# A hybrid attention block on one core: the rotary key and the first split moved in among the query projections

## The chip, the cores and the metric

The kernel runs on one core of one Trainium2 chip. The metric is the device time of one execution in microseconds: 716.95 us, the median of 3 runs (716.85 to 717.15). The profile below is of one further execution of 716.98 us.

A core has five engines with a queue each, and an engine works its queue strictly in order: TensorE (PE, matmuls; PEld is its weight load), VectorE (DVE), ScalarE (ACT), GpSimd (POOL) and SyncE (SP, which issues most transfers). They wait for each other by counting semaphores only.

## The reference

One layer on 512 tokens of width 2048, in float32. What matters here is the first half:

```python
h = rms_norm(x, norm_in_w)
proj = jnp.einsum('bsd,dc->bsc', h, w_in)
a_q, a_k, a_v, a_g, b_cq, b_ckv, b_kr, b_g = split_columns(proj)

qa = apply_rope(a_q.reshape(bsz, seq, A_HEADS, A_HEAD_DIM), cos_a, sin_a)
ka = apply_rope(a_k.reshape(bsz, seq, A_KV_HEADS, A_HEAD_DIM), cos_a, sin_a)
out_a = swa_sink_attention(qa, ka, va, sinks_a) * jax.nn.silu(a_g)
...
kb_rope = apply_rope(b_kr[:, :, None, :], cos_b, sin_b)[:, :, 0, :]
out_b = mla_attention(qb_nope, qb_rope, kb_nope, kb_rope, vb) * jax.nn.silu(b_g)
x = x + jnp.einsum('bsc,cd->bsd', jnp.concatenate([out_a, out_b], axis=-1), w_out)
return rms_norm(x, final_norm_w)
```

Mixer A is a windowed attention of 16 heads of 64 (1024 query columns `a_q`), with a sink per head. Mixer B is a latent attention of 8 heads whose keys share one rotary part, `b_kr`, of 64 columns.

## The kernel before, in words

Every product is made of three matmuls of split operands: a float32 tile is split into a high part (ScalarE, a copy to the rounded type) and a low part (GpSimd for the weights, VectorE for most else: value less high part), and `three` adds high x high, low x high and high x low into one PSUM bank.

The weights come as 110 chunks of 128x1024 in one stream, in the order in which TensorE takes them. A chunk has three stations: a raw buffer (two of them, `w_raw`, filled by SyncE's transfers, each of which waits until the low part of the chunk two before is made), and its high and low parts (four buffers each, `w_hi` and `w_lo`). ScalarE may write the high part of chunk c when `w_used` says that TensorE has begun chunk c - 3, that is ended chunk c - 4; GpSimd follows with the low part. ScalarE does this three chunks ahead (`AHEAD`), in a loop over the chunks of the first half.

The projections are made transposed: a bank holds 128 output columns for all 512 tokens. `columns` (L952; the matmuls themselves are in `three`, L946, L949 and L950) takes for one chunk and one tile two of the 16 slices of the width, so 6 matmuls; four tiles use a chunk, so 24 matmuls, and a tile is complete after eight chunks. The order is: K, V and the kv latent (8 chunks, banks 0 to 3), the query latent (8, banks 4 to 7), mixer A's queries (16 chunks: tiles 0 to 3 in banks 0 to 3, then tiles 4 to 7 in banks 4 to 7, with some transposes and sums for the norms after the fourth), the rotary key of mixer B (2 chunks of 24 matmuls, one tile, written twice over so that it fills 128 rows, in bank 3), then the gates (32 chunks, four turns of eight, banks 0 to 3). A gate turn also carries one quarter of mixer A: in half chunk `hf` TensorE does scores, transposes of the probabilities and products as the tables `AT_SCORES`, `AT_TRANSPOSE` and `AT_PV` say. In the first turn the first score stands at `hf` 4, so behind two gate chunks; it writes bank 4.

VectorE takes the banks out. For a rotary tile `rotate_terms` multiplies the bank by the cosines (L628) and four quarters of 32 rows by the sines (L631), after which the bank is free (`proj_evac`, or `gate_evac` for the key); an add makes the tile (L688 for queries, L694 for the key). It then splits the key (L735, L737), and with ScalarE (L377, L388, L382) the operands of mixer A's first turn: K (low part L740), queries (low part L752), V (L745).

What sets the order around the change is the code itself, engine by engine. On VectorE: eight query tiles, the key, the key's split, the low parts of K and of the first turn's queries, then the first maxima. On ScalarE the first turn's high parts stand behind the whole loop over the chunks, and wait until mixer A's K and all eight query tiles are rotated. On TensorE the fourth tile of the first gate chunk waits for `gate_evac` 4, the key taken out of bank 3; the first score waits for `a_q_lo`, the queries' low part.

Of the kernel before, what the change touches and what calls it, by code (L numbers as in the profile page):

```python
# [14 lines left out]
P = 128  # L15
# [20 lines left out]
QA0 = CQ0 + 8  # L36
KR0 = QA0 + 16
GT0 = KR0 + 2
PB0 = GT0 + 32
# [5 lines left out]

T_CQ, T_QA, T_KR, T_GT = 4, 8, 16, 17
T_PB = T_GT + 16
# [33 lines left out]
def build(nc, w_stream, x_t, x_nat, gains, final_w, tables, out):  # L81
    with ExitStack() as ctx:
# [228 lines left out]
        def _(act):  # L311
# [41 lines left out]

            for c in range(GT0):
                if c + 2 < 8:
                    x_parts(c + 2)
                high_part(c + AHEAD, c + AHEAD)
                if c == CQ0:
                    root(1, B[7][:, :], D_MODEL)
                if c == QA0:  # L360

                    act.wait_ge(proj_evac, T_QA)
                    act.activation(sq[:, 0, :], ckv[:, :, :].rearrange("p a b -> p (a b)"), ACT.Square).then_inc(squares, 1)
                    act.activation(sq[:, 1, :], cq[:, 0:2, :].rearrange("p a b -> p (a b)"), ACT.Square).then_inc(squares, 1)
                    act.wait_ge(norm_sum, 1)
                    act.activation(acc[:, :], cq[:, 2:4, :].rearrange("p a b -> p (a b)"), ACT.Square).then_inc(squares, 1)
                if c == QA0 + 4:
                    root(2, B[4][:, :], KV_LORA)
                    act.wait_ge(norm_recip, 2)
                    root(3, B[5][:, :], Q_LORA)  # L370
                    act.wait_ge(lat_scaled, 1)
                    act.activation(ckv_hi[:, :, :], ckv[:, :, :], ACT.Copy).then_inc(lat_hi, 1)


            def a_split_k(t):
# [8 lines left out]
            def a_split_q(t):  # L384
                act.wait_ge(a_scores, 4 * t)
                for e in range(2):
                    h = slice(64 * e, 64 * e + 64)
                    act.activation(qs[h, :, :, e, :], mixed[h, 2 * t:2 * t + 2, :].rearrange("p m (c q) -> p m c q", q=CHUNK), ACT.Copy)\  # L388
                        .then_inc(a_q_hi, 1)

            def a_exps(t, u):
# [20 lines left out]

            act.wait_ge(a_zeroed, 1)
            act.wait_ge(v_kept, 1)
            act.wait_ge(rotated, 9)
            a_split_k(0)
            a_split_q(0)
            a_split_v(0)
            for t in range(4):
                for hf in range(17):  # L420
                    if hf in AT_TRANSPOSE[t]:
                        a_pt_high(t, AT_TRANSPOSE[t][hf])
                    if hf in AT_PV[t]:
# [5 lines left out]
                    if hf == Q_SPLIT_AT and t < 3:  # L429
                        if t == 1:  # L430
# [152 lines left out]
        def _(dve):  # L583
# [93 lines left out]
            ins.then_inc(v_kept, 1)  # L677

            dve.wait_ge(norm_total, 3)
# [3 lines left out]
            dve.sem_inc(gate_evac, 3)  # L683
            for m in range(A_TILES):
                dve.wait_ge(proj_done, T_QA + 1 + m)
                dve.wait_ge(rotated, 1 + m)
# [6 lines left out]
            dve.wait_ge(lat_scaled, 2)  # L693
            dve.tensor_tensor(t3[:, :], t1[:, :], t2[:, :], ALU.add).then_inc(rotated, 1)  # L694


# [36 lines left out]

            dve.wait_ge(rotated, 10)
            dve.tensor_copy(kr_hi[:, :], t3[:, :]).then_inc(lat_hi, 1)  # L735
            dve.wait_ge(lat_hi, 2)
            dve.tensor_tensor(kr_lo[:, :], t3[:, :], kr_hi[:, :].bitcast(F32), ALU.subtract).then_inc(lat_lo, 1)  # L737
            def a_split_k(t):
# [204 lines left out]
        def _(pe):  # L943
# [51 lines left out]

            for s in range(16):
                first = s < 8
                pe.wait_ge(w_lo_ready, QA0 + s + 1)
                for ct in range(4):
                    if s == 0:  # L1000
                        pe.wait_ge(proj_evac, ct + 1)
                    if s == 8 and ct == 0:
                        pe.wait_ge(norm_root, 3)
                        pe.wait_ge(v_kept, 1)
                    columns(QA0 + s, (0, 1, 2, 3) if first else (4, 5, 6, 7), (ct,), (2 * (s % 8), 2 * (s % 8) + 1), ct == 0)
                if s == 3:
                    pe.wait_ge(proj_evac, T_QA)
                    pe.wait_ge(tables_landed, 48)
# [5 lines left out]
                    pe.wait_ge(norm_sum, 3)  # L1014
                    pe.matmul(B[5][:, :], ones[:, :], sq[:, 0, 0:SEQ], start=True, stop=True).then_inc(norm_total, 1)
            pe.wait_ge(proj_evac, T_QA + 4)
# [21 lines left out]
            def a_transpose(t, u):  # L1038
                slot = u % 2
                pe.wait_ge(a_probs, A_QUADS * t + u + 1)  # L1040
                pe.wait_ge(a_pt_lo, A_QUADS * t + u + 1)
                for k in range(4):
                    ins = pe.transpose(B[6][:, P * k:P * k + P], pa[:, slot, k, :], ident[:, :])
                ins.then_inc(a_turned, 1)

            def a_product(t, i):
                pe.wait_ge(a_pt_lo, A_QUADS * t + i + 2)
                pe.wait_ge(a_out, A_QUADS * t + i + 1)
                if i == 0:
                    pe.wait_ge(a_kv_lo, t // 2 * 2 + 2)  # L1050
# [7 lines left out]
            for t in range(4):  # L1058
                for hf in range(16):
# [4 lines left out]
                    if hf in AT_SCORES[t]:  # L1064
                        if AT_SCORES[t][hf] == 0:
                            pe.wait_ge(proj_evac, T_KR)
                            pe.wait_ge(a_q_lo, t + 1)
                            pe.wait_ge(a_kv_lo, t // 2 * 2 + 1)
# [162 lines left out]
def laid_out_weights(w_in, w_q_b, w_kv_b, w_out):  # L1231

    def cols(*parts):
        return np.concatenate(parts, axis=1)

    def chunked(w, ks):
# [6 lines left out]
    a_q, a_k, a_v, a_g, b_cq, b_ckv, b_kr, b_g = (w_in[:, o[i]:o[i + 1]] for i in range(8))  # L1243
    stream = [chunked(cols(a_k, a_v, b_ckv), 2), chunked(b_cq, 2), chunked(a_q[:, 0:SEQ], 2), chunked(a_q[:, SEQ:], 2),
              chunked(cols(b_kr, b_kr), 8)]
    for t in range(4):
# [55 lines left out]
```

## Time and profile before

| | |
|---|---|
| median of 3 runs | 716.95 us |
| the profiled execution | 716.98 us |
| its span in the profile | 715.0 us |
| TensorE busy | 683.7 us, 96% of the span |
| GpSimd, VectorE, ScalarE busy | 321.6, 316.6, 303.2 us |
| TensorE waiting for others | six waits, the longest in total 9.4 us |
| granted TensorE clock, mean | 0.996 |

The span runs from the first to the last instruction in the record; 1.98 us of the execution lie around it. Times of rows are microseconds from the span's start. Matmuls overlap: one lasts about 0.39 us, and the next begins after about 0.23, so the pace is read from the starts. In a timeline a bracket behind a row says how long the engine was idle before it, and who ended that.

### The profile page before, as it was taken

The numbers are of one execution on the slowest core, as the hardware profiler recorded it, in microseconds if no ns is written. First come the engines' busy times: TensorE is split into PE (matmuls) and PEld (weight loads), VectorE is DVE, ScalarE is ACT, GpSimd is POOL, SyncE is SP. The second block draws the span as 40 slices with busy tenths as digits, with TensorE's granted clock in tenths as the row PEclk, the third lists the DMA queues.
The fourth block names the chain that finished last, engine by engine and source line by source line (L and its number), as shares of the span: only waits on it lengthen the run. The fifth ranks groups of instructions, "written<-read, shape, count | busy, mean of one in ns | idle before, by whom it ended". The sixth has DMA issues, their size and how long they took to land.

```text
span 715.0 us, 9017 instructions
## 1 busy us (share of the span) xinstructions
PE 683.7 (96%) x3282; PEld 567.6 (79%) x3282; DVE 316.6 (44%) x515; ACT 303.2 (42%) x573; POOL 321.6 (45%) x150
## 2 busy tenths in 40 slices
PE   5999999999979999999999997999999999999995
PEld 4888887888858888888888786878778888888884
DVE  6957120980693553543443576776852110100013
ACT  6722232212124564564464475566653141322233
POOL 3654443444433233433443335545675275464630
PEclk9999999999999999999999999999999999999999
DMA  8632222333221122212322312210121932232215
GB/s 286 218 125 98 103 88 89 89 97 110 88 88 61 60 89 89 88 60 89 96 81 89 119 59 89 89 61 29 60 60 60 352 119 89 88 117 88 89 48 217
DMA packets 21588, 73.47 MB, mean 103 GB/s; under 512 B 2352, under 2 KB 2480, under 8 KB 21424
## 3 DMA queue, kind: packets, MB, share of 16 engines
q1 hardware_dynamic: 18144, 66.07, 27.2%
q10 hardware_dynamic: 3408, 6.90, 2.7%
q8 instruction: 25, 0.41, 0.2%
q14 instruction: 11, 0.09, 0.0%
HBM read 68.77 MB, written 4.19 MB: 102 GB/s over the span
## 4 chain that ended last, share of the span: by engine, by line
issue 40%; PE 32%; POOL 18%; DVE 5%; ACT 3%; DMA 1%; POOLq 0%; SPq 0%; DVEq 0%; ACTq 0%
POOL w_lo L244 18%; PE bank L946 10%; PE bank L950 10%; PE bank L949 10%; DVE t L811 1%; DVE pb L852 1%; PE bank L1142 1%; DVE st_b L844 1%; DMA xs<-x_t 1%; DVE ptb_lo L857 1%; ACT pb L475 1%; PE bank L1132 0%; PE bank L1133 0%; DMA w_raw<-w_stream 0%; ACT x_hi L323 0%
## 5 line engine op out<-in xcount | busy, mean ns | idle before, releaser
L244 POOL TENSOR_TENSOR w_lo<-w_raw,w_hi 128x1024 fp32r<-128x1024 f32 x109 | 266.4, 2448 | 324.3 <-ACT w_hi L317 323.7
L946 PE MATMUL bank<-x_hi,w_hi 128*128 128x512 f32 x520 | 204.9, 394 | 2.9 <-DVE t L631 2.9
L317 ACT ACTIVATE w_hi<-w_raw 128x1024 fp32r<-128x1024 f32 x110 | 116.1, 1058 | 210.0 <-PE bank L946 190.7
L950 PE MATMUL bank<-x_lo,w_hi 128*128 128x512 f32 x520 | 202.9, 390 | 0.0
L949 PE MATMUL bank<-x_hi,w_lo 128*128 128x512 f32 x520 | 202.5, 389 | 0.0
L946 PEld LDWEIGHTS bank<-x_hi,w_hi 128*128 128x128 f32 x520 | 97.8, 188 | 23.3 <-DVE t L631 3.3
L950 PEld LDWEIGHTS bank<-x_lo,w_hi 128*128 128x128 f32 x520 | 97.6, 188 | 20.7
L949 PEld LDWEIGHTS bank<-x_hi,w_lo 128*128 128x128 f32 x520 | 97.7, 188 | 19.5 <-issue 0.5
L946 PE MATMUL bank<-w_hi,mx_hi 128*128 128x512 f32 x256 | 101.0, 394 | 0.0
L949 PE MATMUL bank<-w_hi,mx_lo 128*128 128x512 f32 x256 | 100.0, 391 | 0.0
L950 PE MATMUL bank<-w_lo,mx_hi 128*128 128x512 f32 x256 | 99.9, 390 | 0.0
L920 DVE TENSOR_TENSOR y<-bank,y 128x512 f32<-128x512 f32 (+1 forms) x16 | 11.1, 692 | 126.8 <-PE bank L950 126.8
L950 PEld LDWEIGHTS bank<-w_lo,mx_hi 128*128 128x128 f32 x256 | 48.1, 188 | 10.3
L946 PEld LDWEIGHTS bank<-w_hi,mx_hi 128*128 128x128 f32 x256 | 48.1, 188 | 10.1 <-POOL w_lo L244 0.3
L949 PEld LDWEIGHTS bank<-w_hi,mx_lo 128*128 128x128 f32 x256 | 48.1, 188 | 9.8
L475 ACT ACTIVATE pb<-bank,st_b 128x128 f32<-128x128 f32 (+3 forms) x32 | 16.9, 528 | 36.5 <-DVE st_b L844 31.8
L397 ACT ACTIVATE pa<-bank,st_a 128x128 f32<-128x128 f32 x64 | 22.7, 366 | 22.2 <-DVE st_a L708 22.1
L731 DVE TENSOR_TENSOR mixed<-bank,o_low 64x256 f32<-64x256 f32 x32 | 13.5, 422 | 33.0 <-ACT o_low L411 32.7
L631 DVE TENSOR_TENSOR t<-bank,sin_r 32x512 f32<-32x512 f32 x40 | 27.5, 687 | 0.5
L723 DVE TENSOR_TENSOR pta_lo<-bank,pta_hi 128x512 fp32r<-128x512 f32 x16 | 11.1, 692 | 33.0 <-ACT pta_hi L404 32.9
L1142 PE MATMUL bank<-ident,pb 128*128 128x128 f32 x80 | 15.0, 286 | 9.4 <-DVE ptb_lo L857 9.4
L606 DVE SCALAR_TENSOR_TENSOR x_lo<-xs,gain,x_hi 128x512 fp32r<-128x512 f32 x16 | 21.6, 1388 | 3.7 <-ACT x_hi L323 3.7
(177 smaller groups left out, 911.1 us busy)
## 6 DMA issues: line engine op xcount, KB each, us to landing
w_raw<-w_stream SPq DMA_DIRECT2D x110, 512.0 KB, 3.3
xs<-x_t SPq DMA_DIRECT2D x8, 512.0 KB, 4.4
y<-x_nat ACTq DMA_DIRECT2D x4, 1024.0 KB, 9.1
out<-y SPq DMA_DIRECT2D x8, 512.0 KB, 3.6
fw<-final_w ACTq DMA_DIRECT2D x1, 1024.0 KB, 15.6
cos_b<-tables ACTq DMA_DIRECT2D x2, 256.0 KB, 2.7
sin_b<-tables ACTq DMA_DIRECT2D x2, 256.0 KB, 2.9
cos_r<-tables ACTq DMA_DIRECT2D x1, 256.0 KB, 3.5
```

The lines of the kernel that those rows point to most:

```text
L244: pool.tensor_tensor(w_lo[:, s % HL, :], w_raw[:, s % RAW, :], w_hi[:, s % HL, :].bitcast(F32), ALU.subtract)\
L317: act.activation(w_hi[:, s % HL, :], w_raw[:, s % RAW, :], ACT.Copy).then_inc(w_hi_ready, 1)
L397: act.activation(pa[:, slot, k, :], B[4 + slot][:, P * k:P * k + P], ACT.Exp, bias=st[:, 1, k:k + 1], scale=A_SCALE, accum_out=st[:, 3, k: ...
L475: act.activation(pb[:, u % 4, 0:n], B[4 + u % 2][:, 0:n], ACT.Exp, bias=st_b[:, u % 4, 0:1], accum_out=st_b[:, u % 4, 2:3]).then_inc(b_exp, 1)
L606: ins = dve.scalar_tensor_tensor(out=x_lo[:, k, :], in0=xs[:, j % 2, SEQ * h:SEQ * h + SEQ], scalar=g_in[:, k:k + 1], op0=ALU.mult, in1=x_ ...
L631: ins = dve.tensor_tensor(t2[32 * q:32 * q + 32, :], src[32 * o:32 * o + 32, :], sin[32 * q:32 * q + 32, :], ALU.mult)
L723: dve.tensor_tensor(pta_lo[:, :], B[6][:, :], pta_hi[:, :].bitcast(F32), ALU.subtract).then_inc(a_pt_lo, 1)
L731: ins = dve.tensor_tensor(out_e, by_head[h, e], o_low[h, :, :, :], ALU.add)
L946: ins = pe.matmul(dst, ah, bh, start=start, stop=False)
L949: pe.matmul(dst, al, bh, start=False, stop=False)
L950: return pe.matmul(dst, ah, bl, start=False, stop=stop)
L1142: ins = pe.transpose(B[6][:, P * kt:P * kt + P], pb[:, w % 4, P * kt:P * kt + P], ident[:, :])
```

## The change

The instructions are the same; their order is not.

- The weight stream: the rotary key's two chunks stand behind the first six query chunks instead of behind all sixteen. Chunk numbers (`KR0`, `GT0`) and the semaphore counts (`T_KR`, `T_QA`) follow.
- TensorE: after query chunk 5 it projects the key, into bank 4 instead of bank 3. Query chunks 6 to 12 go as before, and the second four tiles wait in bank 4 until the key is out. The last three query chunks (`QA_LAST` = 13) are run tile by tile: all three chunks for tile 4, then for tile 5, 6 and 7. The first of them is released at its first matmul, the other two when the fourth tile begins on them.
- VectorE: the key's rotation and split stand ahead of all query tiles. Query tiles 0 to 3 are turned, then the low parts of K and of the first turn's queries are made, then tiles 4 to 7 are turned.
- ScalarE: the first turn's high parts are made inside the loop over the chunks (`SPLIT_A_AT`, at query chunk 14 by number, behind the high part of chunk 33), once the first two query tiles are rotated.
- The first turn's scores, first transposition and first product now wait (`proj_evac`) until VectorE has taken tiles 4 to 7 out of the banks that they write.

```diff
-KR0 = QA0 + 16
-GT0 = KR0 + 2
+KR_AT = 6
+QA_LAST = 13
+SPLIT_A_AT = QA0 + 14
+KR0 = QA0 + KR_AT
+GT0 = QA0 + 16 + 2
...
-T_CQ, T_QA, T_KR, T_GT = 4, 8, 16, 17
+T_CQ, T_KR, T_QA, T_GT = 4, 8, 9, 17
...
                 high_part(c + AHEAD, c + AHEAD)
+                if c == SPLIT_A_AT:
+                    act.wait_ge(a_zeroed, 1)
+                    act.wait_ge(v_kept, 1)
+                    act.wait_ge(rotated, 4)
+                    a_split_k(0)
+                    a_split_q(0)
+                    a_split_v(0)
...
-            act.wait_ge(a_zeroed, 1)
-            act.wait_ge(v_kept, 1)
-            act.wait_ge(rotated, 9)
-            a_split_k(0)
-            a_split_q(0)
-            a_split_v(0)
             for t in range(4):
...
+            dve.wait_ge(proj_done, T_KR + 1)
+            dve.wait_ge(rotated, 1)
+            rotate_terms(B[4], cos_r, sin_r, T_KR + 1)
+            dve.wait_ge(lat_scaled, 2)
+            dve.tensor_tensor(t3[:, :], t1[:, :], t2[:, :], ALU.add).then_inc(rotated, 1)
+            dve.wait_ge(rotated, 2)
+            dve.tensor_copy(kr_hi[:, :], t3[:, :]).then_inc(lat_hi, 1)
...
-            dve.wait_ge(proj_done, T_KR + 1)
-            dve.wait_ge(rotated, 1 + A_TILES)
-            rotate_terms(B[3], cos_r, sin_r, 4, gate_evac)
...
+            for m in range(4):
+                turn_queries(m)
             a_split_k(0)
             a_split_q(0)
+            for m in range(4, A_TILES):
+                turn_queries(m)
             for t in range(4):
...
-            for s in range(16):
+            for s in range(QA_LAST):
                 first = s < 8
-                pe.wait_ge(w_lo_ready, QA0 + s + 1)
+                if s == KR_AT:
+                    pe.wait_ge(norm_root, 2)
+                    for kr in range(2):
+                        pe.wait_ge(w_lo_ready, KR0 + kr + 1)
+                        columns(KR0 + kr, (4,), (0,), tuple(range(8 * kr, 8 * kr + 8)), True, width=P)
...
+                        pe.wait_ge(proj_evac, T_KR + 1)
...
+            for ct in range(4):
+                for s in range(QA_LAST, 16):
+                    c = QA0 + s + 2
+                    if ct == 0:
+                        pe.wait_ge(w_lo_ready, c + 1)
+                    columns(c, (4, 5, 6, 7), (ct,), (2 * (s % 8), 2 * (s % 8) + 1), ct == (0 if s == QA_LAST else 3))
             pe.wait_ge(proj_evac, T_QA + 4)
-            for s in range(2):
-                pe.wait_ge(w_lo_ready, KR0 + s + 1)
-                columns(KR0 + s, (3,), (0,), tuple(range(8 * s, 8 * s + 8)), True, width=P)
...
+                if t == 0 and u < 2:
+                    pe.wait_ge(proj_evac, T_QA + 5 + u)
```

VectorE's order before, from the turn of the last query tile to the first score's maxima (`t_86` and `t_87` are the two halves of a rotation, `t_88` the rotated key):

```order
L628 TENSOR_TENSOR t_86<-bank,cos_r 128x512 [waits rotated,proj_done]
L631 TENSOR_TENSOR t_87<-bank,sin_r 32x512 x4
L694 TENSOR_TENSOR t_88<-t_86,t_87 128x512 [waits lat_scaled,gate_evac]
L735 CAST kr_hi<-t_88 128x512 [waits rotated]
L737 TENSOR_TENSOR kr_lo<-t_88,kr_hi 128x512 [waits lat_hi]
L740 TENSOR_TENSOR ks_lo<-k_dup,ks_hi 128x512 [waits a_kv_hi]
L752 TENSOR_TENSOR qs<-mixed,qs 64x16x64 [waits a_q_hi] x2
L702 TENSOR_REDUCE st_a<-bank 128x4 [waits a_scores]
```

The same engine in the changed kernel, first where the key now stands (behind the copies of V, ahead of the first query tile):

```order
L682 COPY v_f<-bank 128x512
L634 TENSOR_TENSOR t_86<-bank,cos_r 128x512 [waits rotated,proj_done]
L637 TENSOR_TENSOR t_87<-bank,sin_r 32x512 x4
L689 TENSOR_TENSOR t_88<-t_86,t_87 128x512 [waits lat_scaled,proj_evac]
L691 CAST kr_hi<-t_88 128x512 [waits rotated]
L693 TENSOR_TENSOR kr_lo<-t_88,kr_hi 128x512 [waits lat_hi]
L697 MEMSET ks_hi 128x64 [waits lat_lo,norm_total]
```

The key has moved ahead of eight turns. And where the split now stands, between the turn of tile 3 and that of tile 4 in the changed kernel:

```order
L705 TENSOR_TENSOR mixed<-t_86,t_87 128x512 [waits proj_evac]
L746 TENSOR_TENSOR ks_lo<-k_dup,ks_hi 128x512 [waits a_kv_hi]
L758 TENSOR_TENSOR qs<-mixed,qs 64x16x64 [waits a_q_hi] x2
L634 TENSOR_TENSOR t_86<-bank,cos_r 128x512 [waits rotated,proj_done]
L637 TENSOR_TENSOR t_87<-bank,sin_r 32x512 x4
```

What now stands directly ahead of the first maxima is the turn of tile 7, not the split.

TensorE's order before, at the end of the queries (with buffer numbers: the last matmuls of tile 7 in bank 7, then the key in bank 3):

```order
L949 MATMUL bank7<-x_hi_49,w_lo_59 128x512
L950 MATMUL bank7<-x_lo_50,w_hi_58 128x512
L946 MATMUL bank3<-x_hi_49,w_hi_58 128x512 [waits w_lo_ready,proj_evac]
L949 MATMUL bank3<-x_hi_49,w_lo_59 128x512
L950 MATMUL bank3<-x_lo_50,w_hi_58 128x512
```

and in the changed kernel, where the last query chunk's tile 7 is followed by the first gate chunk in bank 0:

```order
L959 MATMUL bank7<-x_hi_49,w_lo_59 128x512
L960 MATMUL bank7<-x_lo_50,w_hi_58 128x512
L956 MATMUL bank0<-x_hi_49,w_hi_58 128x512 [waits w_lo_ready,gate_evac,consts_set,proj_evac]
L959 MATMUL bank0<-x_hi_49,w_lo_59 128x512
L960 MATMUL bank0<-x_lo_50,w_hi_58 128x512
```

The 48 matmuls of the key are gone from this place, and the gates follow the queries directly.

## Rows read from the trace of the kernel before

**Rows 1.** The page's first section: busy us (share), instructions.
```profile
PE 683.7 (96%) x3282; PEld 567.6 (79%) x3282; DVE 316.6 (44%) x515; ACT 303.2 (42%) x573; POOL 321.6 (45%) x150
```
**Rows 2.** TensorE's waits: waiting line, releaser, us in total, times, longest.
```profile
PE bank L1142 <- DVE ptb_lo L857: 9.4, 11, 3.7
PE bank L972 <- ACT x_hi L323: 7.4, 1, 7.4
PE bank L946 <- DVE t L631: 2.9, 1, 2.9
PE bank L1030 <- DVE qs L752: 2.2, 1, 2.2
...
PE bank L1043 <- DVE pa L718: 0.6, 1, 0.6
```
**Rows 3.** TensorE's timeline, first wait: start, us, instruction, count, [idle before].
```profile
195.78 0.39 PE L946 MATMUL bank<-x_hi,w_hi 128*128 128x512 f32 x1
...
202.35 0.39 PE L950 MATMUL bank<-x_lo,w_hi 128*128 128x512 f32 x1
205.61 0.50 PE L946 MATMUL bank<-x_hi,w_hi 128*128 128x512 f32 x1 [2.87 <-DVE t L631]
```
**Rows 4.** TensorE's timeline, second wait, first transposition, second turn's first score.
```profile
212.34 0.39 PE L950 MATMUL bank<-x_lo,w_hi 128*128 128x512 f32 x1
214.95 0.30 PE L1030 MATMUL bank<-ks_hi,qs 128*128 128x128 f32 x1 [2.22 <-DVE qs L752]
...
215.91 0.48 PE L946 MATMUL bank<-x_hi,w_hi 128*128 128x512 f32 x1
...
224.20 0.60 PE L1043 MATMUL bank<-ident,pa 128*128 128x128 f32 x4
...
260.66 0.22 PE L1030 MATMUL bank<-ks_hi,qs 128*128 128x128 f32 x1
...
261.54 0.48 PE L946 MATMUL bank<-x_hi,w_hi 128*128 128x512 f32 x1
```
**Rows 5.** VectorE's timeline, from the values' copies to the first probabilities.
```profile
139.52 1.28 DVE L676 COPY v_f<-bank 128x512 f32<-128x512 f32 x2
...
183.74 0.69 DVE L628 TENSOR_TENSOR t<-bank,cos_r 128x512 f32<-128x512 f32 x1 [24.19 <-PE bank L950]
...
188.07 0.69 DVE L628 TENSOR_TENSOR t<-bank,cos_r 128x512 f32<-128x512 f32 x1
...
195.93 1.71 DVE L688 TENSOR_TENSOR mixed<-t,t 128x512 f32<-128x512 f32 x1
...
202.77 2.79 DVE L631 TENSOR_TENSOR t<-bank,sin_r 32x512 f32<-32x512 f32 x4
...
206.78 2.78 DVE L737 TENSOR_TENSOR kr_lo<-t,kr_hi 128x512 fp32r<-128x512 f32 x1
209.49 2.88 DVE L740 TENSOR_TENSOR ks_lo<-k_dup,ks_hi 128x512 fp32r<-128x512 f32 x1
212.39 2.45 DVE L752 TENSOR_TENSOR qs<-mixed,qs 64x1024 fp32r<-64x1024 f32 x2
...
220.64 0.69 DVE L718 TENSOR_TENSOR pa<-pa,st_a 128x512 f32<-128x512 f32 x1
```
**Rows 6.** ScalarE's timeline, end of the query chunks and the first turn's split.
```profile
193.55 1.06 ACT L317 ACTIVATE w_hi<-w_raw 128x1024 fp32r<-128x1024 f32 x1 [4.38 <-PE bank L946]
202.13 0.63 ACT L377 ACTIVATE ks_hi<-k_dup 128x512 fp32r<-128x512 f32 x1 [7.52 <-DVE mixed L688]
...
204.81 0.63 ACT L382 ACTIVATE va<-v_f 128x512 fp32r<-128x512 f32 x1
```
**Rows 7.** GpSimd's timeline, the low parts of weights in the same stretch.
```profile
194.69 2.40 POOL L244 TENSOR_TENSOR w_lo<-w_raw,w_hi 128x1024 fp32r<-128x1024 f32 x1 [3.04 <-ACT w_hi L317]
206.47 5.35 POOL L244 TENSOR_TENSOR w_lo<-w_raw,w_hi 128x1024 fp32r<-128x1024 f32 x2 [9.38 <-ACT w_hi L317]
```
**Rows 8.** The page's DMA issues: queue, count, KB each, us to landing.
```profile
w_raw<-w_stream SPq DMA_DIRECT2D x110, 512.0 KB, 3.3
```

More of the change, by code:

```diff
@@ L352, in root @@
                 act.activation(t2[:, :], total, ACT.Sqrt, bias=eps[:, :], scale=1.0 / width).then_inc(norm_root, 1)
[L354 to L372, printed above, removed]
             def a_split_k(t):
@@ L389, in a_split_q @@
                         .then_inc(a_q_hi, 1)
+            for c in range(GT0):
+                if c + 2 < 8:
+                    x_parts(c + 2)
+                high_part(c + AHEAD, c + AHEAD)
+                if c == SPLIT_A_AT:
[5 more added lines that the diff above has]
+                    a_split_v(0)
+                if c == CQ0:
+                    root(1, B[7][:, :], D_MODEL)
+                if c == QA0:
+                    act.wait_ge(proj_evac, T_KR)
+                    act.activation(sq[:, 0, :], ckv[:, :, :].rearrange("p a b -> p (a b)"), ACT.Square).then_inc(squares, 1)
+                    act.activation(sq[:, 1, :], cq[:, 0:2, :].rearrange("p a b -> p (a b)"), ACT.Square).then_inc(squares, 1)
+                    act.wait_ge(norm_sum, 1)
+                    act.activation(acc[:, :], cq[:, 2:4, :].rearrange("p a b -> p (a b)"), ACT.Square).then_inc(squares, 1)
+                if c == QA0 + 4:
+                    root(2, B[4][:, :], KV_LORA)
+                    act.wait_ge(norm_recip, 2)
+                    root(3, B[5][:, :], Q_LORA)
+                    act.wait_ge(lat_scaled, 1)
+                    act.activation(ckv_hi[:, :, :], ckv[:, :, :], ACT.Copy).then_inc(lat_hi, 1)
             def a_exps(t, u):
@@ L429, in _ @@
                     if hf == Q_SPLIT_AT and t < 3:
+                        if t == 0:
+                            act.wait_ge(rotated, 2 + A_TILES)
                         if t == 1:
@@ L677, in _ @@
             ins.then_inc(v_kept, 1)
+            dve.wait_ge(proj_done, T_KR + 1)
[5 more added lines that the diff above has]
+            dve.tensor_copy(kr_hi[:, :], t3[:, :]).then_inc(lat_hi, 1)
+            dve.wait_ge(lat_hi, 2)
+            dve.tensor_tensor(kr_lo[:, :], t3[:, :], kr_hi[:, :].bitcast(F32), ALU.subtract).then_inc(lat_lo, 1)
             dve.wait_ge(norm_total, 3)
@@ L682, in _, with turn_queries @@
             dve.memset(ks_lo[:, 0:CHUNK].bitcast(F32), 0.0).then_inc(a_zeroed, 1)
-            dve.sem_inc(gate_evac, 3)
-            for m in range(A_TILES):
+            dve.sem_inc(gate_evac, 4)
+            def turn_queries(m):
                 dve.wait_ge(proj_done, T_QA + 1 + m)
-                dve.wait_ge(rotated, 1 + m)
+                dve.wait_ge(rotated, 2 + m)
                 rotate_terms(B[m], cos_r, sin_r, T_QA + 1 + m)
                 dve.tensor_tensor(mixed[:, m, :], t1[:, :], t2[:, :], ALU.add).then_inc(rotated, 1)
-            dve.wait_ge(proj_done, T_KR + 1)
-            dve.wait_ge(rotated, 1 + A_TILES)
-            rotate_terms(B[3], cos_r, sin_r, 4, gate_evac)
-            dve.wait_ge(lat_scaled, 2)
-            dve.tensor_tensor(t3[:, :], t1[:, :], t2[:, :], ALU.add).then_inc(rotated, 1)
             def a_maxima(t, u):
@@ L732, in a_take @@
                 ins.then_inc(a_out, 1)
[L734 to L737, printed above, removed]
             def a_split_k(t):
@@ L994, in _ @@
                     columns(CQ0 + s, (4, 5, 6, 7), (ct,), (2 * s, 2 * s + 1), ct == 0)
-            for s in range(16):
+            for s in range(QA_LAST):
                 first = s < 8
-                pe.wait_ge(w_lo_ready, QA0 + s + 1)
+                if s == KR_AT:
[3 more added lines that the diff above has]
+                        columns(KR0 + kr, (4,), (0,), tuple(range(8 * kr, 8 * kr + 8)), True, width=P)
+                c = QA0 + s + (2 if s >= KR_AT else 0)
+                pe.wait_ge(w_lo_ready, c + 1)
                 for ct in range(4):
@@ L1004, in _ @@
                         pe.wait_ge(v_kept, 1)
-                    columns(QA0 + s, (0, 1, 2, 3) if first else (4, 5, 6, 7), (ct,), (2 * (s % 8), 2 * (s % 8) + 1), ct == 0)
+                        pe.wait_ge(proj_evac, T_KR + 1)
+                    columns(c, (0, 1, 2, 3) if first else (4, 5, 6, 7), (ct,), (2 * (s % 8), 2 * (s % 8) + 1), ct == 0)
                 if s == 3:
-                    pe.wait_ge(proj_evac, T_QA)
+                    pe.wait_ge(proj_evac, T_KR)
                     pe.wait_ge(tables_landed, 48)
@@ L1041, in a_transpose @@
                 pe.wait_ge(a_pt_lo, A_QUADS * t + u + 1)
+                if t == 0 and u == 0:
+                    pe.wait_ge(proj_evac, T_QA + 7)
                 for k in range(4):
@@ L1048, in a_product @@
                 pe.wait_ge(a_out, A_QUADS * t + i + 1)
+                if t == 0 and i == 0:
+                    pe.wait_ge(proj_evac, T_QA + 8)
                 if i == 0:
@@ L1065, in _ @@
                         if AT_SCORES[t][hf] == 0:
-                            pe.wait_ge(proj_evac, T_KR)
                             pe.wait_ge(a_q_lo, t + 1)
@@ L1243, in laid_out_weights @@
     a_q, a_k, a_v, a_g, b_cq, b_ckv, b_kr, b_g = (w_in[:, o[i]:o[i + 1]] for i in range(8))
-    stream = [chunked(cols(a_k, a_v, b_ckv), 2), chunked(b_cq, 2), chunked(a_q[:, 0:SEQ], 2), chunked(a_q[:, SEQ:], 2),
-              chunked(cols(b_kr, b_kr), 8)]
+    first_q = chunked(a_q[:, 0:SEQ], 2)
+    stream = [chunked(cols(a_k, a_v, b_ckv), 2), chunked(b_cq, 2), first_q[:KR_AT], chunked(cols(b_kr, b_kr), 8), first_q[KR_AT:],
+              chunked(a_q[:, SEQ:], 2)]
     for t in range(4):
```

1 line of the change is left out of this document (added).

## The prediction, made before the changed kernel ran

> **What bounds the kernel now.** I read the page's first section, then TensorE's own list of waits, then its timeline round the two waits that lie in the stretch the diff touches, and last VectorE's, ScalarE's and GpSimd's rows there. TensorE is busy for 96% of the span [rows 1], and between its stops the 128x512 matmuls start at one pace: 30 of them from 195.78 to 202.35, so 29 steps of 0.2266 us [rows 3]. Nothing else is near that share. So time can only come from TensorE's stops. The list has six [rows 2]; the 7.4 us (start of the kernel), the 9.4 and two short ones belong to code whose work the diff leaves alone. Two remain. The 2.9 us: after the matmul that starts at 202.35 the next would start at 202.58, and starts at 205.61 [rows 3]. That is the first gate chunk's fourth tile, which needs bank 3, and bank 3 holds the rotary key until VectorE has rotated it (its four quarter multiplies run from 202.77 to 205.56) [rows 5]. The 2.2 us: after 212.34 the next would start at 212.57, and the first score starts at 214.95 [rows 4], when VectorE ends the second low part of the first turn's queries (212.39 + 2.45 = 214.84) [rows 5]. Both have one source: VectorE turns four query tiles from 183.74 on (before which it sat idle for 24.19 us), then the key, then splits key and queries, all in one queue [rows 5]; ScalarE's share of the split stood idle for 7.52 us until the last turn was done [rows 6].
>
> **The change part by part.** Durations are those of the profiled execution: 716.98 us, that is its span of 715.0 and 1.98 round it; the median shown is 716.95, so the two are one number here.
>
> *What goes.* First wait: 205.61 - 202.58 = 3.03. Second: 214.95 - 212.57 = 2.38. After each restart TensorE is a little slow: the 30 matmuls from 205.61 to 212.34 take 6.73 where 29 steps of the pace are 6.57, so 0.16 [rows 3, 4]; the first score with its mask takes 215.91 - 214.95 = 0.96, and the next turn's, entered without a wait, 261.54 - 260.66 = 0.88, so 0.08 [rows 4]. Together 5.65.
>
> *What is added on TensorE.* No instruction: 24 matmuls a chunk before and after, in another order. The gates' first matmul thus stands where it stood, at 202.58 - 18 x 0.2266 = 198.50. Two things in the new order aren't in the old one. A tile now gets 18 matmuls in a row into one bank instead of 6. The rows before have both sides of that: the key put 48 in a row into bank 3 (187.62 to 198.50, the first part of the 30 in [rows 3]), and queries and gates change bank every 6; the pace is the same 0.23 in either. I take 0; from below and above it is the 0.01 by which starts are rounded, over 72 matmuls at most 0.7 either way if it were on each. And three chunks must lie ready at once, since the last three queries start at 198.50 - 72 x 0.2266 = 182.18 and the second and third of them are wanted 1.36 and 2.72 later.
>
> *Weights.* In the trace a chunk's high part starts at 193.55, 0.49 after TensorE began the chunk that frees its buffer (198.50 - 5.44 = 193.06), the low part starts at 194.69 and ends at 197.09 [rows 6, 7]: 4.03 from release to ready. The last query chunk is released when TensorE begins the chunk just ahead of the three, at 182.18 - 5.44 = 176.74, so ready at 180.8 and wanted at 184.9. The gates' second chunk is released only at the fourth tile, at 182.18 + 60 x 0.2266 = 195.78, ready at 199.81, wanted at 198.50 + 5.44 = 203.94: 4.1 to spare. The third is released at 197.14, its low part follows that one on GpSimd, 202.2, wanted after 210. The fourth's transfer starts when the second's raw buffer is free (199.8), 3.3 to land [rows 8], 1.06 and 2.40 for the parts, about 207, wanted at 215.7. So 0.
>
> *The key.* Its two chunks run from 133.24 to 144.12. VectorE has by then ended the copies of the values (139.52 + 1.28) [rows 5], rotates at 144.3 for 0.69 + 2.79, and bank 4 is free at 147.8; the queries need it at 198.50 - 8 x 5.44 = 155.0. The rest took 4.0 (205.56 to 209.56, a stretched low part in it) and ends about 151.8, and four turns of 4.33 (183.74 to 188.07 is one) end near 169: all in VectorE's 24.19 us hole, price 0. Without that hole the key's 8 us would stand ahead of the queries' second half, which has 7.2 to spare.
>
> *The split.* ScalarE makes its four pieces behind the high part of chunk 33: 178.3 to 181.5 by its own rows (202.13 to 205.44) [rows 6]; its next job is released at 182.18. VectorE's part (2.88 + 2.45 in the trace) ends by 184.3, and its fifth turn can't start before the fifth tile is projected, 182.18 + 18 x 0.2266 + 0.20 = 186.46. Price 0.
>
> *What is late next.* Four turns of 4.33 from 186.46 end at 203.8. The first score starts at 198.50 + 48 x 0.2266 = 209.38 and takes 0.88, so its maxima can't begin before 210.3: 6.5 to spare. All that follows hangs on TensorE and moves forward as one.
>
> The added `proj_evac` waits on score, transposition and product have VectorE's turns ahead of them; the earliest is wanted at 209.38, and its bank is free about 190.
>
> *A rule against it.* An add of two SBUF tiles on VectorE took 0.69, and 1.71 at 195.93 while GpSimd had the low part from 194.69 to 197.09; the key's and K's low parts took 2.78 and 2.88 under GpSimd's pair from 206.47 [rows 5, 7]. The Trainium skill, SBUF — State Buffer, section Who interferes with whom, says that a VectorE instruction with two SBUF inputs and a GpSimd one that reads SBUF shut each other out for the whole instruction; the trace agrees in these rows. By that rule the new order, which puts two low parts (195.8 to 202.2) beside the last turns, delays two adds, and by it the low parts can be late too. By the rows that is 2 x 1.02 to 2 x 2.19 on VectorE, against 6.5 to spare, and at most 0.69 on each low part, against 4.1: nothing in the sum, but it is the first rival.
>
> Sum: 716.98 - 5.65 = 711.33, so **711.3**.
>
> **Rivals.**
> *A. VectorE late by collisions.* If each of the four adds takes 2.88 instead of 0.69, the last turn ends at 203.8 + 8.8 = 212.6, the maxima are 2.3 late, and with the probabilities' own product stretched as much (2.19) the first transposition gets them 4.5 later than planned. In the trace they were ready at 221.33 for 224.20 [rows 5, 4], 2.9 to spare: TensorE waits 1.6, 712.9. For it: the stretched rows. Against: one low part per 5.44 us can't meet every add. Chance 0.07.
> *B. Slower: weights in series.* The three last chunks hold three of four buffers until the fourth tile. If the gates' second chunk then needed transfer, high and low part one after another from the gates' start (3.3 + 1.06 + 2.40 and some 0.8 of hand-overs, 7.6), it would come at 206.1, 2.1 late: 713.4. If the following chunks ran in series as well, each would lose 7.6 - 5.44 = 2.2 more, and from the third such chunk on (2.1 + 2 x 2.2 = 6.5, over 5.65) the kernel is slower than before; five give 10.9, and 722. For it: the pause between two low parts grows from 11.8 us (194.69 to 206.47) [rows 7] to some 13. Against: TensorE did not stop for weights after those 11.8, and two raw buffers let transfers run beside the parts. One chunk late 0.04, slower 0.04.
> *C. No change: the stop moves to the key's bank.* TensorE's new wait for bank 4 at 155.0 eats the gain if VectorE frees it at 160.7 instead of 147.8. For it: its work ahead of that ran up to 140.8 in the trace, 3.3 before the key is projected. Against: 7.2 to spare, and 13 would be needed. 716.9, chance 0.03.
>
> **How the numbers follow.** Forecast 0.82, A 0.07, B's late chunk 0.04, C 0.03, B slower 0.04. Of no change a measurement of this kernel tells 0.2%, 1.4 us (runs spread over 0.3): faster 0.93 (forecast, A, late chunk), same 0.03, slower 0.04. Range: up to 713.4, the late chunk; down to 711.3 less the 0.6 of a transposition's wait that could fall in the new rhythm [rows 2] and less the runs' 0.15, so 710.5.
>
> **What would show it.** Right: in TensorE's waits no row for the rotary multiply and none for the split of the queries, leaving 7.4, 9.4, 1.1, 0.6 or so; the gates' first matmul near 198.5 and the first score near 209.4 with no idle before either; the key's rotation near 144, ScalarE's split near 178 with no long wait, the last turn's end near 204; a span near 709.3. Wrong: a TensorE wait on GpSimd's low part near 204 (B), on bank 4's rotation near 155 (C), or on the probabilities near 218 (A); a matmul pace other than 0.227 between 182 and 198; or a wait later in the program that grew by as much as these two shrank.

## The result and the profile after

The changed kernel takes 710.64 us (median of 4 runs, 709.98 to 711.24) against 717.05 for the kernel before on the same chip; the ratio is 0.9908, 95% interval 0.9895 to 0.992. The forecast was 711.3, in a range from 710.5 to 713.4. Taken on the forecast's own 716.95, the ratio gives 710.35, just under that range; two of the four runs, 709.98 and 710.31, lie under it as well. Run again (below) the kernel takes 711.37 against 717.08, ratio 0.9927 (0.9913 to 0.994). By the medians it is faster by 5.7 to 6.4 us, by the ratios, which are not the quotients of the medians, by 5.2 to 6.6; the sum had 5.65.

The page's first lines, as in [rows 1]: TensorE is busy 1.4 us less in a span 6.0 us shorter.

```profile
span 709.0 us, 9019 instructions
PE 682.3 (96%) x3282; PEld 567.3 (80%) x3282; DVE 317.4 (45%) x515; ACT 303.0 (43%) x573; POOL 320.4 (45%) x150
```

TensorE's waits, as in [rows 2]:

```profile
PE bank L1168 <- DVE ptb_lo L867: 9.5, 11, 3.5
PE bank L982 <- ACT x_hi L326: 7.8, 1, 7.8
PE bank L956 <- DVE vb_lo L840: 1.1, 1, 1.1
PE bank L1068 <- DVE pa L728: 0.6, 1, 0.6
```

The rows for the rotary multiply (2.9) and for the queries' split (2.2) are gone and none is new. TensorE's timeline where they stood, to be laid beside [rows 3, 4] (start, us, instruction, count):

```profile
208.43 0.40 PE L960 MATMUL bank<-x_lo,w_hi 128*128 128x512 f32 x1
208.67 0.22 PE L1053 MATMUL bank<-ks_hi,qs 128*128 128x128 f32 x1
...
209.56 0.48 PE L956 MATMUL bank<-x_hi,w_hi 128*128 128x512 f32 x1
...
217.84 0.60 PE L1068 MATMUL bank<-ident,pa 128*128 128x128 f32 x4
```

The last gate matmul is followed by the first score 0.24 later, with no idle time, and the gates go on behind the score at 209.56 instead of 215.91.

VectorE, as in [rows 5]: the key in the old hole, the split between the turns, the end of the turns, the first maxima.

```profile
143.58 0.69 DVE L634 TENSOR_TENSOR t<-bank,cos_r 128x512 f32<-128x512 f32 x1 [3.51 <-PE bank L960]
...
178.12 2.48 DVE L746 TENSOR_TENSOR ks_lo<-k_dup,ks_hi 128x512 fp32r<-128x512 f32 x1 [8.41 <-ACT ks_hi L359]
180.63 2.45 DVE L758 TENSOR_TENSOR qs<-mixed,qs 64x1024 fp32r<-64x1024 f32 x2
...
197.91 1.72 DVE L705 TENSOR_TENSOR mixed<-t,t 128x512 f32<-128x512 f32 x1
...
203.27 0.70 DVE L705 TENSOR_TENSOR mixed<-t,t 128x512 f32<-128x512 f32 x1
209.78 0.69 DVE L712 TENSOR_REDUCE st_a<-bank 128x4 f32<-128x512 f32 x1 [5.82 <-PE bank L1058]
```

VectorE now waits 5.82 for the first score. GpSimd, as in [rows 7]: the gates' second and third chunk follow one another and are ready by 201.9, the second wanted near 203.

```profile
196.68 5.21 POOL L247 TENSOR_TENSOR w_lo<-w_raw,w_hi 128x1024 fp32r<-128x1024 f32 x2 [11.20 <-ACT w_hi L320]
```

So the mechanism is the forecast's, and the two profiles differ by 6.0 where the sum has 5.65. What the sum did not see shows in mixer B, where TensorE makes its longest stop of that part in either kernel, ahead of the second transposition. The timeline's row, and the windows from there (stretch, us, busy time and count of PE, PEld, DVE, ACT, POOL, then TensorE's granted clock, DMA share, GB/s):

```profile
429.69 0.41 PE L1168 MATMUL bank<-ident,pb 128*128 128x128 f32 x2 [3.53 <-DVE ptb_lo L867]
```

```profile
428.00:430.00 2.00, 0.31 (x3) 0.34 (x4) 1.23 (x4) 1.81 (x5) 0.08 (x1) 1.00 0.04 16
430.00:432.00 2.00, 2.00 (x7) 1.59 (x7) 1.06 (x4) 1.76 (x5) 1.21 (x1) 0.62 0.32 83
432.00:434.00 2.00, 2.00 (x11) 1.94 (x10) 0.36 (x2) 0.60 (x3) 1.27 (x1) 0.53 0.50 179
434.00:436.00 2.00, 2.00 (x13) 1.69 (x13) 0.91 (x3) 1.54 (x5) 0.38 (x1) 1.00 0.00 0
```

TensorE stood for 3.53 us, then was busy throughout two stretches at a granted clock of 0.62 and 0.53, near the lower level of 1.2 GHz, and at 2.4 GHz again from 434. In the kernel before, the clock behind the two removed waits was 1.00 (the first row, behind the first of them). Behind the same stop in mixer B, of 3.69 there, it fell too:

```profile
206.00:208.00 2.00, 2.00 (x10) 1.64 (x9) 1.93 (x3) 0.79 (x2) 1.53 (x1) 1.00 0.00 0
```

```profile
436.16 0.66 PE L1142 MATMUL bank<-ident,pb 128*128 128x128 f32 x2 [3.69 <-DVE ptb_lo L857]
```

```profile
436.00:438.00 2.00, 1.84 (x6) 1.58 (x7) 1.06 (x4) 1.57 (x5) 1.28 (x1) 0.50 0.08 15
438.00:440.00 2.00, 2.00 (x12) 1.71 (x11) 0.56 (x3) 0.87 (x2) 1.05 (x1) 0.68 0.75 247
```

The experiments ask two things: which parts of the change are needed, and whether that stop is why runs of one kernel differ by more than the forecast allowed.

### The profile page after: what moved, and what is told of

It reads as the page before. It is cut to its first block, busy times and chain, and to the rows that moved or that the text cites. A ratio compares the mean times of both kernels' runs of the same rounds, so it can differ in the third digit from the quotient of the medians.

```text
span 709.0 us, 9019 instructions
## 1 busy us (share of the span) xinstructions
PE 682.3 (96%) x3282; PEld 567.3 (80%) x3282; DVE 317.4 (45%) x515; ACT 303.0 (43%) x573; POOL 320.4 (45%) x150
## 4 chain that ended last, share of the span: by engine, by line
issue 39%; PE 32%; POOL 18%; DVE 5%; ACT 3%; DMA 1%; POOLq 0%; ACTq 0%; SPq 0%; DVEq 0%
POOL w_lo L247 18%; PE bank L956 10%; PE bank L960 10%; PE bank L959 10%; DVE t L821 1%; DVE pb L862 1%; PE bank L1168 1%; DVE st_b L854 1%; DMA xs<-x_t 1%; DVE ptb_lo L867 1%; ACT pb L481 1%; PE bank L1159 0%; PE bank L1158 0%; DMA w_raw<-w_stream 0%; DVE mixed L766 0%
```

## The experiments

All were timed in 5 rounds; the kernel before beside them took 717.08, 717.09 and 717.27 us in three sets.

**Both kernels again, unchanged.**

> The changed kernel once more, unaltered, for the size of the gain. Theory W (the two waits are all): from the first norm matmul to the end it is 5.3 to 5.7 us shorter than before, and whatever the median shows beyond that is start-up luck, since the first norm matmul stood at 53.5 us in the trace before and at 52.8 in the one after, in code that the change leaves alone; medians 5.3 to 5.7 apart over many rounds, each within 0.7 of that. Rival L (something in the change also shortens the start or the later program): medians 6.4 to 6.6 apart again, and the first norm matmul again near 52.8.

> The kernel before, unaltered, against itself. Theory W: ratio 1.000 within 0.001, but the first norm matmul moves by some tenths of a microsecond from the 53.5 of the earlier trace, and the span from there to the end stays at 661.5 within 0.3. Rival L: the first norm matmul stays at 53.5 within 0.1, so that 52.8 belongs to the changed kernel.

Measured: 711.37 (710.79 to 713.25, 5 runs) and 716.93 (716.39 to 718.14, 11 runs; ratio 1.0002, 0.9993 to 1.0011). The medians' gain of 5.6 to 5.7 is the sum's, but runs of one kernel lie up to 2.5 us apart. The profiles missed the first expectation: from the first norm matmul to the end of the span the changed kernel is 4.4 us shorter than before (710.1 - 53.04 against 715.0 - 53.52), not 5.3 to 5.7. In this profile of it the clock after mixer B's stop stayed low longer:

```profile
428.00:430.00 2.00, 0.00 (x0) 0.00 (x0) 1.17 (x5) 1.63 (x5) 0.00 (x0) 0.57 0.15 59
430.00:432.00 2.00, 1.97 (x6) 1.71 (x7) 1.06 (x4) 1.57 (x5) 1.28 (x1) 0.50 0.18 30
432.00:434.00 2.00, 2.00 (x8) 1.71 (x7) 0.41 (x2) 0.74 (x2) 1.18 (x1) 0.50 0.66 233
434.00:436.00 2.00, 2.00 (x11) 1.82 (x11) 1.05 (x4) 1.28 (x5) 0.09 (x1) 0.72 0.00 0
```

Each run also has a mean granted clock, and by it the changed kernel's nine runs fall in order: two at 0.998 took 709.98 and 710.31, five at 0.994 took 710.79 to 711.37, two at 0.991 and 0.992 took 712.13 and 713.25. The profiles show the 710.97 (0.994) and the 712.13 (0.991); the profile without the tile order, in the next experiment, is at 0.998 and has no fall before the last matmul.

**The tile-by-tile order left out, and that order alone.** In the changed kernel `QA_LAST` = 16 gives the old order of the last chunks; in the kernel before the new order alone is put in.

```diff
-QA_LAST = 13
+QA_LAST = 16
```

```diff
-            for s in range(16):
+            for s in range(QA_LAST):
...
+            for ct in range(4):
+                for s in range(QA_LAST, 16):
+                    if ct == 0:
+                        pe.wait_ge(w_lo_ready, QA0 + s + 1)
+                    columns(QA0 + s, (4, 5, 6, 7), (ct,), (2 * (s % 8), 2 * (s % 8) + 1), ct == (0 if s == QA_LAST else 3))
```

> The changed kernel, but all sixteen query chunks run chunk by chunk, so tiles 4 to 7 are complete within 4 us of each other at the end. Theory W with VectorE's queue as I read it: turns 4 to 7 run from 194.6 to 212 or 213, so the first maxima come 2 to 3 us late, and the 2.9 us that the probabilities have to spare before the first transposition swallow it: the same time as the changed kernel, 711.0 to 711.6, with a wait of 0 to 0.5 for the probabilities. Rival: the tile-by-tile order is what frees VectorE in time, and without it TensorE waits 2 us or more at the first score or transposition: 713 or more.

> The kernel before with one part of the change alone: the last three query chunks run tile by tile; the key stays behind the queries in bank 3, the first turn's split stays at the end. By VectorE's rows the turns then end near 193, the key is rotated at 198.7 to 202.2 against 202.6 when its bank is wanted, and the low parts of K and queries end at 207 to 209.5 against the first score at 209.4: both waits gone or under 0.4 in all, 711.3 to 711.7, so this part alone would be enough. Rival: the key's place is needed, the wait for bank 3 stays at 3 us: 714 or more.

Measured: 711.1 (710.12 to 712.76; 0.9925, 0.9911 to 0.9939) and 711.32 (710.97 to 711.85; 0.9925, 0.9911 to 0.9938): by the times either half of the change, the key and the split or the tile order, does what the whole does. Without the tile order the turns end late, and VectorE starts the maxima without a pause:

```profile
211.78 0.69 DVE L705 TENSOR_TENSOR mixed<-t,t 128x512 f32<-128x512 f32 x1
212.50 0.69 DVE L712 TENSOR_REDUCE st_a<-bank 128x4 f32<-128x512 f32 x1
...
217.00 0.69 DVE L728 TENSOR_TENSOR pa<-pa,st_a 128x512 f32<-128x512 f32 x1
```

The maxima begin 2.7 later than in the changed kernel; the probabilities are ready at 217.00 + 0.69, and the first transposition begins at 218.19, so 0.5 is left and no wait comes of it. With the tile order alone the key's second part is turned at 198.27 (202.77 in [rows 5]), and the queries' low part ends at 204.19 + 4.55 = 208.74, the score starting at 208.84 (the last row is TensorE's):

```profile
197.57 0.69 DVE L629 TENSOR_TENSOR t<-bank,cos_r 128x512 f32<-128x512 f32 x1 [4.90 <-PE bank L951]
198.27 2.79 DVE L632 TENSOR_TENSOR t<-bank,sin_r 32x512 f32<-32x512 f32 x4
...
204.19 4.55 DVE L753 TENSOR_TENSOR qs<-mixed,qs 64x1024 fp32r<-64x1024 f32 x2
210.03 0.69 DVE L703 TENSOR_REDUCE st_a<-bank 128x4 f32<-128x512 f32 x1 [1.29 <-PE bank L1041]
...
208.84 0.30 PE L1036 MATMUL bank<-ks_hi,qs 128*128 128x128 f32 x1 [0.44 <-issue]
```

Running tile by tile hands VectorE its first late tile sooner, and with that the key, 4.5 us in all. The first wait (2.87) is gone; of the second TensorE still stands 0.44 (the profile names no releaser), and the queries' low part, which took 4.55 instead of 2.45, ends 0.1 before the score. The tile order alone thus takes away most of the two waits, not quite all: 5.0 of 5.7 us by the table further below. The profile without the tile order kept a clock of 1.00 in mixer B, after a stop of 3.55; it had the shortest span of these four kernels, 708.0:

```profile
430.01 0.41 PE L1168 MATMUL bank<-ident,pb 128*128 128x128 f32 x2 [3.55 <-DVE ptb_lo L867]
```

```profile
430.00:432.00 2.00, 1.99 (x12) 1.72 (x12) 1.06 (x4) 1.60 (x5) 1.28 (x1) 1.00 0.15 35
```

**The key alone, and the split alone**, each put into the kernel before with the other two parts as they were. Of the edits only TensorE's part for the key and ScalarE's for the split are shown; VectorE's order follows, as in the whole change.

```diff
-            for s in range(2):
...
-                columns(KR0 + s, (3,), (0,), tuple(range(8 * s, 8 * s + 8)), True, width=P)
...
+                if s == KR_AT:
...
+                    for kr in range(2):
...
+                        columns(KR0 + kr, (4,), (0,), tuple(range(8 * kr, 8 * kr + 8)), True, width=P)
```

```diff
+                if c == SPLIT_A_AT:
...
+                    a_split_k(0)
+                    a_split_q(0)
+                    a_split_v(0)
```

> The kernel before with the rotary key alone moved among the queries; the first turn's split and the order of the last chunks as before. Theory by the sum's steps: the wait of the fourth gate tile (3.03 us) goes, but the first score still waits for the split that follows VectorE's turns, which did not move, so that its wait grows by about what the first gave, from 2.4 to 5 or more: 716 to 718, nothing gained. Rival (the waits add up independently): 713.9.

> The kernel before with the first turn's split alone moved amid the queries; the rotary key and the order of the last chunks as before. By the sum's steps the wait for the queries' low part (2.38 us) goes and the one for the key's bank (3.03 us) stays: 717.0 - 2.4 = 714.6. Rival (VectorE, which now has the split ahead of the last turns and the key behind them, frees the key's bank later): its wait grows by up to the 3.3 us of the split's VectorE part, and the time is 717 to 718.

Measured: 720.62 (720.11 to 721.08; ratio 1.0048, 1.0034 to 1.0062) and 717.91 (717.16 to 719.36; 1.0011, 1.0002 to 1.002). Neither part alone gains, and the first loses: it lies above the 716 to 718 that were expected of it. With the key alone:

```profile
215.66 0.47 PE L1050 MATMUL bank<-ks_hi,qs 128*128 128x128 f32 x1 [6.55 <-DVE qs L757]
```

```profile
214.00:216.00 2.00, 0.34 (x2) 0.34 (x2) 1.59 (x2) 1.98 (x4) 0.13 (x1) 0.50 0.00 0
216.00:218.00 2.00, 2.00 (x10) 2.00 (x10) 0.20 (x1) 0.74 (x1) 2.00 (x1) 0.50 0.00 0
218.00:220.00 2.00, 2.00 (x6) 1.52 (x5) 1.97 (x2) 0.00 (x0) 2.00 (x2) 0.50 0.30 90
```

The first wait is gone, and the second has grown from 2.22 to 6.55: the key's 10.9 us of TensorE work no longer stands between the queries' end and the first score. After it the clock is 0.50: score and mask take 217.52 - 215.66 = 1.86 instead of 0.96, and the six matmuls that follow 2.64 instead of 1.36. So the waits together are 6.55 - 2.22 - 2.87 = 1.46 longer, and the low clock costs 0.9 + 1.3: 3.7 in all; 3.5 was measured. The expectation had the longer wait and not the clock. With the split alone the key's bank comes free later:

```profile
206.95 0.50 PE L953 MATMUL bank<-x_hi,w_hi 128*128 128x512 f32 x1 [3.98 <-DVE t L635]
```

```profile
208.00:210.00 2.00, 2.00 (x6) 1.57 (x5) 0.78 (x2) 0.36 (x1) 0.00 (x0) 0.50 0.00 0
210.00:212.00 2.00, 2.00 (x7) 1.60 (x7) 0.00 (x0) 0.69 (x1) 1.23 (x1) 0.67 0.00 0
```

The wait is 3.98 instead of 2.87, the clock falls behind it, and the way from the restart to the first score takes 215.50 - 206.95 = 8.55 where the kernel before took 212.57 - 205.61 = 6.96: 1.1 + 1.6 given up for the 2.2 won. The forecast of 714.6 missed, since it let the waits add up; its rival, 717 to 718, was right.

**The stop in mixer B filled, in either kernel.** 14 matmuls into a bank that is free there, whose result nothing reads, stand ahead of the first transposition.

```diff
+                        if p == 0 and step == "T0":
+                            pe.wait_ge(a_out, 17)
+                            for _ in range(14):
+                                pe.matmul(B[7][:, :], kr_hi[:, 0:P], kn_hi[0][:, 0, :], start=True, stop=True)
```

> The changed kernel with 14 extra 128x128 matmuls, whose result nothing reads, ahead of mixer B's first transposition, where TensorE stands for 3.5 us. Theory (the fall of the granted clock after that stop costs up to 2 us, and a different amount in each run): the stop is filled, the granted clock from 425 to 440 us stays at 1.00, and the time is about 710.0 (span about 708.0) with little scatter. Rival (that fall costs nothing): 711.2 as in the runs of the changed kernel, or more, since the 14 matmuls may outlast the stop.

> The kernel before with the same 14 extra matmuls, whose result nothing reads, at the same place. Theory: the granted clock stays at 1.00 there, and the time is about 715.8; against the changed kernel with the same filling the difference is 5.65, the two waits of the sum. Rival: no change, 716.9.

Measured: 710.0 (709.2 to 711.03; 0.9904, 0.9889 to 0.9919) and 715.93 (715.07 to 716.73; 0.9982, 0.9973 to 0.9991), 5.9 apart. TensorE does more work, and the kernel before is faster by 1.2 us. The changed kernel is 0.6 and 1.4 below its medians of the other two sets; the intervals of the ratios overlap, so by the times alone that gain is not clear of the scatter. Its profile shows the clock:

```profile
429.25 0.41 PE L1168 MATMUL bank<-ident,pb 128*128 128x128 f32 x2 [0.29 <-DVE ptb_lo L867]
```

```profile
430.00:432.00 2.00, 1.84 (x13) 1.57 (x12) 1.28 (x4) 1.89 (x5) 0.81 (x2) 1.00 0.50 157
432.00:434.00 2.00, 2.00 (x13) 1.74 (x12) 1.24 (x3) 1.82 (x5) 1.33 (x2) 1.00 0.28 106
```

The second transposition comes no sooner (376.9 after the first norm matmul, as without the filling); what is won is the clock behind it, about 1.0 in the kernel before and 1.2 or more in the changed one by the table's last stretch. The little scatter that was expected did not come: 1.8 and 1.7 us lie between lowest and highest.

**The last gate's multiplications moved**, two steps later (with them, one step later, ScalarE's transfers that wait for them), or right behind mixer B's first maxima; and the latter with the tile order alone.

```diff
-                        if p == 0 and f == 3:
+                        if p == 0 and f == 4:
...
-                    if p == 0 and step == "F" and f == 2:
+                    if p == 0 and step == "F" and f == 4:
                         gate(3)
```

```diff
                         b_maxima(w)
                         late = w
+                        if w == 0:
+                            gate(3)
...
-                    if p == 0 and step == "F" and f == 2:
-                        gate(3)
```

> The changed kernel with VectorE's multiplications for the last gate two steps later in mixer B's first block. Theory (VectorE's 2.4 us there are what the first transposition waits for): the stop falls from 3.5 to about 1.2 us, the granted clock stays at 1.00, and the time is 2.5 to 3.5 us less, about 708. Rival: the 2.4 us come back as a wait of one of the transpositions that follow, and the time stays at 711.

> The changed kernel with VectorE's multiplications for the last gate not in the second step of mixer B's first block but right behind its first maxima, where VectorE stands 1.8 us. Theory (they take 2 times 0.69 us there and fit into that stand): TensorE's stop at mixer B's second transposition falls from 3.5 to about 1.4 us, the fourth transposition has no stop of 1.5 us as it had with the gate later, the granted clock stays at 1.00, and the time is about 708.0. Rival (the gate delays the first normalisation, so that the first transposition waits): 709.5 or more, as with the gate later.

> The kernel before with two edits alone: the last three query chunks tile by tile, and the last gate's multiplications right behind mixer B's first maxima. Theory (the tile order alone takes both waits away, the gate's place takes the later stop away): as with the gate early in the changed kernel, about 708.0, within 0.5 of it. Rival (without the key and the split moved something is late): 1 us or more above it.

Measured: 709.55 (709.1 to 710.05; 0.9895, 0.988 to 0.991), **708.16** (707.24 to 708.96; 0.9877, 0.9861 to 0.9892) and 708.54 (707.96 to 709.04; 0.9882, 0.9867 to 0.9897). With the multiplications moved later, the rival was right by half: the stop falls to 1.41, but one of 1.51 comes back at the fourth transposition; the clock stays at 1.00 up to the last matmul. In the changed kernel they took 2.37 us at 425.09, beside GpSimd; moved earlier they take 1.28, in a pause of VectorE and GpSimd:

```profile
419.12 1.28 DVE L766 TENSOR_TENSOR mixed<-mixed,gate_tmp 128x512 f32<-128x512 f32 x2
421.19 0.16 DVE L860 RECIPROCAL st_b<-st_b 128x1 f32<-128x1 f32 x1 [0.78 <-ACT pb L481]
```

```profile
428.01 0.41 PE L1168 MATMUL bank<-ident,pb 128*128 128x128 f32 x2 [1.41 <-DVE ptb_lo L867]
```

VectorE still waits 0.78 behind them, and no other stop comes of it: TensorE's waits for `ptb_lo` sum to 7.5, of which 1.4 is this one, where the changed kernel had 9.5 with one of 3.5. This version beats both kernels. Its profile shows both parts of the gain over the changed kernel: the transposition comes 374.75 after the first norm matmul (428.01 - 53.26; 376.90 in the changed kernel), and from there to the last matmul it takes 269.97 (697.98 - 428.01) instead of 271.18, with the clock at 1.00. The last one differs from the kernel before in the order of three chunks and the place of two multiplications alone, and its interval overlaps that of the best; it lies just above the 708.0 to 708.5 that were expected. Of its wait at the first score 0.5 is left, as with the tile order alone.

## Why the prediction was right in its mechanism and too narrow in its range

*The two waits.* Right, in place and size. From the first norm matmul (the first that needs the whole input) to the second transposition of mixer B the profiles show nearly one number for each kernel (start of the first norm matmul; from it to that transposition; from there to the last matmul, us, so for the kernel before 53.52, 436.16 - 53.52 and 706.90 - 436.16; and whether the granted clock fell behind the transposition):

| kernel, profiled run | start | to transposition | to last matmul | clock falls |
|---|---|---|---|---|
| before | 53.52 | 382.64 | 270.74 | yes |
| before, again | 53.33 | 382.73 | 270.74 | yes |
| before, filled | 53.92 | 382.57 | 269.70 | no |
| before, tile order alone | 52.38 | 377.67 | 270.88 | yes |
| changed | 52.79 | 376.90 | 271.18 | yes |
| changed, again | 53.04 | 376.99 | 271.99 | yes |
| changed, no tile order | 53.14 | 376.87 | 269.91 | no |
| changed, filled | 52.31 | 376.94 | 269.94 | no |

The change is in the second column: 382.57 to 382.73 before against 376.87 to 376.99 changed, 5.6 to 5.9 apart, with 5.65 foretold. The 6.0 between the first profile of before and the first of the changed kernel is this column's 5.74, plus 0.73 of start and less 0.44 of the last.

*The steps priced at 0* (new order, weights, key, split, turns). All hidden, and near the hour given: the key turned at 143.58 (144.3), ScalarE's split from 177.47 (178.3), the last turn ended at 203.97 (203.8), the first score at 208.67 (209.38; the 0.71 between them is the earlier start, 0.73). One add took 1.72 instead of 0.69 beside GpSimd's low part, and the split's first part 2.48, as in the rows before; rival A's collisions are there, and the 6.5 to spare (5.82 measured) swallow them. The Trainium skill (SBUF — State Buffer, Who interferes with whom) says that a VectorE instruction with two SBUF inputs contends with a GpSimd one that reads SBUF; these two rows agree. Rivals B and C did not occur: no wait for weights, none for bank 4.

*The step that failed* is the last of "How the numbers follow": the low end, 711.3 less 0.6 less "the runs' 0.15", and behind it the sentence "All that follows hangs on TensorE and moves forward as one". It took the stretches outside the two waits for equal in every run, on the evidence of three runs that lay within 0.3. They are not, and the margin of 0.75 below 711.3 was too small: on the forecast's 716.95 the ratio gives 710.35. The table's third column runs from 269.70 to 271.99: the shortest three are those whose clock stayed up after the second transposition, and the filling, which changes that clock and not the transposition's hour, takes 1.2 us off the median of the kernel before. In the first set of the changed kernel two of four runs had a mean clock of 0.998, as the profile without the tile order, which has no such fall, and they are the only two of its nine runs below 710.5; that they had no fall is inferred from their clock, not shown by a profile. The first column runs from 52.31 to 53.92. The profile of before, on which the sum rests, has 53.52 and 270.74 in them: the best of both would be 1.2 + 1.0 lower, against that margin. The first median fell below 711.3 by 0.7; the repetition's 711.37 is so close in part by luck, with runs from 710.79 to 713.25. The stop of 3.7 in [rows 2] was the place to look at: had the clock behind it been read and its 1.0 been added to the margin, the low end would have been near 709.5 (711.3 - 0.75 - 1.0). The start's 1.2 could not be read from one profile. The Trainium skill (TensorE: Matmul & The Clock Gate, Part 1: The HAM clock gate) says that how many matmuls run slow at the start of one and the same kernel differs from run to run; the profiles here show the like behind a stop in mid-program, for 0 to 2.0 us.

*What the sum had no need to know.* Its two waits were not independent. Taken singly, the key's move made the second wait longer by 4.3, the split's move made the first longer by 1.1; without the tile order they gain only together. The forecast for the whole did not test this, since the whole has all parts in it.

What stays open: what sets the start of the first norm matmul, ahead of which weights and inputs are loaded, and why a stop of 3.55 was followed by a clock of 1.00 in one run where stops of 3.53 to 3.85 were followed by a fall in the others. The range of the runs with the filling shows that more than the clock in mixer B scatters: the changed kernel's four filled runs have a mean clock of 0.997 or 0.998 and still lie 1.8 apart. In the kernel before, the mean clock does not put the runs in order (at 0.993 they took 716.26 to 716.85, at 0.996 716.91 to 717.61), and no profile of it shows a run at 0.993.

## What to carry to other kernels

Two waits of TensorE for VectorE were here one queue, since VectorE serves in the order of its code: price moved pieces together, and expect each alone to push the next. Before a narrow range is given, look behind each long stop at the granted clock, and count the stretch after it as a cost that may or may not come. The cheapest remedies here were an order that starts the waiting engine's supply sooner, and a small job put into a pause that two engines share.

## What was not expected of the hardware

- Behind TensorE's stops of 2.22 and 2.87 us the granted clock was 1.00 in the profiles of the kernel before, behind those of 3.98 and 6.55 it was 0.50; behind the one of 3.5 to 3.9 it fell in seven profiles and not in an eighth, and the way from the second to the fourth transposition took 4.89 us without the fall and up to 6.92 with it.
- 14 matmuls without use made the kernel before 1.2 us faster (717.09 to 715.93).
- The same two multiplications took 2.37 us beside GpSimd's work and 1.28 in its pause.
